# Second-table stages of a two-block transformer kernel: low half parts of the weights moved to GpSimd, modulation rows to VectorE

**Profile.** One profiled execution on the slowest core, in us unless ns is written; L12 is line 12 of the kernel. 1 busy time (PEld: TensorE's weight loads), 2 busy tenths in 40 slices (PEclk: granted clock), 3 DMA queues, 4 the chain that ended last, 5 costly groups with the idle time before them and its releaser, 6 DMA issues.

```text
span 2809.4 us, 53370 instructions
## 1 busy us (share of the span) xinstructions
PE 2724.4 (97%) x16610; PEld 2396.3 (85%) x16610; DVE 2133.0 (76%) x4130; ACT 1322.8 (47%) x2530; POOL 1284.3 (46%) x973
## 2 busy tenths in 40 slices
PE   6999999999999999899999999999999999999998
PEld 6688999999878887799999998788878998776665
DVE  7735996999888886758967898888867544477876
ACT  1115555333455555555564434555555643254553
POOL 4940897666454441005987664544430000154442
PEclk8999999999999999899999999999999999999999
DMA  7634555666666663144554466766644533399994
GB/s 258 217 113 137 179 180 194 203 204 202 228 247 226 238 237 114 56 137 150 181 182 138 166 202 205 263 227 228 233 148 165 181 129 121 116 360 356 356 356 174
DMA packets 179366, 562.52 MB, mean 200 GB/s; under 512 B 16288, under 2 KB 19104, under 8 KB 179120
## 3 DMA queue, kind: packets, MB, share of 16 engines
q1 hardware_dynamic: 176880, 556.86, 57.1%
q10 hardware_dynamic: 2368, 4.19, 0.5%
HBM read 559.94 MB, written 1.05 MB: 200 GB/s over the span
## 4 chain that ended last, share of the span: by engine, by line
PE 78%; PEld 6%; issue 6%; DVE 4%; POOL 2%; ACT 2%; DMA 1%; ACTq 0%; DVEq 0%; PEldq 0%; SPq 0%; POOLq 0%
PE bank L1112 23%; PE bank L1081 20%; PE bank L825 8%; PE bank L1417 7%; PEld bank L1081 6%; PE bank L1061 4%; PE bank L1438 4%; PE bank L884 4%; PE bank L849 1%; POOL arena L2928 1%; PE bank L770 1%; POOL arena L2930 1%; ACT arena L1728 1%; PE bank L1251 1%; DVE a_parts L2460 1%
## 5 line engine op out<-in xcount | busy, mean ns | idle before, releaser
L2880 POOL TENSOR_TENSOR w_parts<-ring,w_parts 128x512 fp32r<-128x512 f32 x512 | 665.3, 1306 | 514.5 <-ACT w_parts L1645 479.8
L1081 PE MATMUL bank<-h_parts,w_parts 128*128 128x256 f32 x6144 | 771.4, 285 | 4.5 <-POOL w_parts L2880 2.3
L1081 PEld LDWEIGHTS bank<-h_parts,w_parts 128*128 128x128 f32 x6144 | 747.5, 192 | 4.8 <-POOL w_parts L2880 2.4
L1645 ACT ACTIVATE w_parts<-ring 128x512 fp32r<-128x512 f32 x512 | 322.8, 631 | 436.5 <-PE bank L1081 435.9
L1112 PE MATMUL bank<-w_parts,a_parts 128*128 128x512 f32 x1536 | 370.3, 397 | 3.5 <-DVE a_parts L2460 3.5
L1112 PE MATMUL bank<-h_parts,a_parts 128*128 128x512 f32 x1536 | 364.1, 392 | 4.4 <-DVE a_parts L2460 4.1
L1112 PEld LDWEIGHTS bank<-h_parts,a_parts 128*128 128x128 f32 x1536 | 285.2, 188 | 75.5 <-DVE a_parts L2460 17.0
L1112 PEld LDWEIGHTS bank<-w_parts,a_parts 128*128 128x128 f32 x1536 | 285.9, 190 | 63.0 <-DVE a_parts L2460 4.5
L825 PE MATMUL bank<-h_parts,w_parts 128*128 128x256 f32 x2304 | 283.4, 285 | 4.1 <-DVE w_parts L2031 4.1
L825 PEld LDWEIGHTS bank<-h_parts,w_parts 128*128 128x128 f32 x2304 | 280.6, 193 | 5.1 <-issue 4.4
L1703 ACT ACTIVATE a_parts<-arena 128x256 fp32r (+1 forms) x256 | 107.0, 418 | 355.7 <-PE bank L1112 355.7
(11 more groups left out here) (399 smaller groups left out, 4257.2 us busy)
## 6 DMA issues: line engine op xcount, KB each, us to landing
ring<-stream SPq DMA_DIRECT2D x594, 512.0 KB, 3.3
arena<-stream SPq DMA_DIRECT2D x105, 1024.0 KB, 7.4
arena<-stream SPq DMA_DIRECT2D x144, 512.0 KB, 4.5
hT<-stream SPq DMA_DIRECT2D x96, 256.0 KB, 3.1
hT<-stream SPq DMA_DIRECT2D x32, 512.0 KB, 4.8
mean<-stream SPq DMA_DIRECT2D x32, 512.0 KB, 4.6
arena<-consts ACTq DMA_DIRECT2D x1, 1536.0 KB, 6.4
xT<-xin ACTq DMA_DIRECT2D x1, 1024.0 KB, 10.6
```

Of the source, the lines that this page charges most:

```text
L1081: mm = pe.matmul(bank[k][:, 0:T], w[:, wp, ws], h_parts[:, hp, 4 * j + q, :], start=(j == 0 and q == 0 and i == 0), stop=(j == 1 and q == ...
L1645: act.activation(w_parts[half % HALVES][:, 0, :], ring[slot_][:, j * 512:(j + 1) * 512], ACT.Copy).then_inc(sem(f"{n}_high"), 1)
L2880: pool.tensor_tensor(w[:, 1, :], ring[(base + k) % RING][:, j * 512:(j + 1) * 512], w[:, 0, :].bitcast(F32), ALU.subtract).then_inc(sem(f" ...
```

**Old kernel.**

- median time: 2817.7 us
- profiled execution, its own time: 2811.54 us
- its span: 2809.4 us
- PE busy over the span: 2724.4 us, 97%
- DVE busy: 2133.0 us, 76%
- ACT busy: 1322.8 us, 47%
- POOL busy: 1284.3 us, 46%
- 719.12 to 1084.85 us: PE, DVE, ACT, POOL busy: 362.50, 303.20, 183.68, 163.24 us of 365.73
- same stretch: granted clock, DMA share: 1.00, 0.64 (228 GB/s)

**Computes.**

```python
def peer(h, w_q, subkeys, u_tab, v_tab):
    ...
        g = jax.nn.softmax(cs.astype(jnp.float32), axis=-1)
        u = u_tab[e]
        a = jax.nn.gelu(jnp.einsum('pd,phkd->phk', xb, u).astype(jnp.float32), approximate=False)
        return jnp.einsum('phk,phkd->pd', g * a, v_tab[e].astype(jnp.float32)).astype(xb.dtype)
...
        mod = c_act @ mod_w[l] + mod_b[l]          # c_act: 1024, mod_w[l]: 1024 x 6144
        sh1, sc1, g1, sh2, sc2, g2 = jnp.split(mod, 6, axis=-1)
...
    kv_mod = c_act @ kv_mod_w + kv_mod_b
```

**Change tried.** POOL makes both low halves of even tiles and the first half of odd tiles; DVE makes the second half of odd tiles. The modulation rows are no longer made on POOL in these stages: DVE makes each as a chain of eight steps on 128x128, `total = w[kk] * c[kk] + total`, with `total` in PSUM (bank 1 or 2), two steps at the head of each tile's work; the last step writes the 128x128 part that TensorE reads. So row i is worked on from tile 4i to 4i+3. Slots of the table are given back to SP by `parts_free`, which TensorE raises after the last matmul of a half; before, they were given back by `low`, raised when the low part was made. The order in which SP issues loads is the same: row c//4 behind tile c, for c % 4 == 3.

```diff
         def v_used(sp, n, c, it=0):
-            sp.wait_ge(sem(f"{n}_low"), it * 2 * V_FIRST + (2 * NK + 2 * (c + 1)))
+            sp.wait_ge(sem(f"{n}_parts_free"), it * 2 * V_FIRST + (DHALVES + 2 * (c + 1)))
...
# TensorE
                         half = 2 * k + e
-                        pe.wait_ge(sem(f"{n}_low"), it * 32 + (2 * NK + half + 1))
+                        if e:
+                            pe.wait_ge(second_low(n, k), it * 8 + (k // 2 + 1))
+                        else:
+                            pe.wait_ge(sem(f"{n}_low"), it * 16 + (2 * NK + k + 1))
...
# DVE
-            def down_low(k, it=0):
-
-                for j in range(2):
-                    half = 2 * k + j
+            def row_down(k, it, c, kk):
+
+                i = k // 4
+                w = mod_buffers(seg)[(j0 + i) % 2][:, kk * P:(kk + 1) * P]
+                total = bank[1 + i % 2][:, 0:P]
+                if kk == 0:
+                    dve.wait_ge(mod_landed[(j0 + i) % 2], it * 32 + 16 * ((j0 + i) // 2 + 1))
+                    dve.tensor_scalar(total, w, c[:, 0:1], None, ALU.mult).then_inc(sem("row_step"), 1)
+                    return
+                dve.wait_ge(sem("row_step"), it * 28 + (7 * (32 * l + i) + kk))
+                if kk == 7:
+                    dve.wait_ge(sem("mod_column"), it * 4 + (j0 + i - n_parts + 1))
+                dve.scalar_tensor_tensor(mod_parts(seg)[i % n_parts] if kk == 7 else total, w, c[:, kk:kk + 1], total, ALU.mult, ALU.add)\
+                   .then_inc(sem("mod_made" if kk == 7 else "row_step"), 1)
+
+            def down_low(k, c, it=0):
+
+                row_down(k, it, c, k % 4 * 2)
+                row_down(k, it, c, k % 4 * 2 + 1)
+                if k % 2:
+                    half = 2 * k + 1
                     dve.wait_ge(sem(f"{n}_high"), it * 32 + (2 * NK + half + 1))
                     w = d_parts[half % DHALVES]
-                    dve.tensor_tensor(w[:, 1, :], v_slot(l, k)[:, j * 512:(j + 1) * 512],
-                                      w[:, 0, :].bitcast(F32), ALU.subtract).then_inc(sem(f"{n}_low"), 1)
+                    dve.tensor_tensor(w[:, 1, :], v_slot(l, k)[:, 512:1024], w[:, 0, :].bitcast(F32), ALU.subtract)\
+                       .then_inc(sem(f"{n}_low_dve"), 1)
                 dve.wait_ge(sem(f"{n}_ahigh"), it * 16 + (k + 1))
                 dve.tensor_tensor(a_parts[:, k % 2, 1, :], W[:, bass.ds(it * 16 + k, 1), :].rearrange("p i t -> p (i t)"),
                                   a_parts[:, k % 2, 0, :].bitcast(F32), ALU.subtract).then_inc(sem(f"{n}_gated"), 1)
...
# POOL
-            for lo, hi, c in ((0, 2, c_b), (2, 8, c2_b if l else c_b)):
-                with pool.Fori(0, hi - lo) as it:
-                    for i in range(4):
-                        j = j0 + 4 * lo + i
-                        mod_pool(pool, seg, i, j, c, it)
+            def down_low(k, it=0):
+
+                for j in range(1 if k % 2 else 2):
+                    half = 2 * k + j
+                    pool.wait_ge(sem(f"{n}_high"), it * 32 + (2 * NK + half + 1))
+                    w = d_parts[half % DHALVES]
+                    pool.tensor_tensor(w[:, 1, :], v_slot(l, k)[:, j * 512:(j + 1) * 512], w[:, 0, :].bitcast(F32),
+                                       ALU.subtract).then_inc(second_low(n, k) if j else sem(f"{n}_low"), 1)
```

More of the change, by code:

```diff
@@ L518, in v_landed_at, with second_low @@
             return 16 * (n + 1)
+        def second_low(n, k):
+            return sem(f"{n}_low_dve" if k % 2 else f"{n}_low_pool")
         def v_used(sp, n, c, it=0):
-            sp.wait_ge(sem(f"{n}_low"), it * 2 * V_FIRST + (2 * NK + 2 * (c + 1)))
+            sp.wait_ge(sem(f"{n}_parts_free"), it * 2 * V_FIRST + (DHALVES + 2 * (c + 1)))
         V_LANDED = [v_landed_at(1, N_V - DRING), v_landed_at(1, N_V - RING)]
@@ L2449, in peer_dve @@
             up_rows_dve(dve, l)
-            def down_low(k, it=0):
-                for j in range(2):
-                    half = 2 * k + j
+            seg = MODS_DOWN[l]
+            j0 = mod_number(seg[0])
+            n_parts = len(mod_parts(seg))
+            def row_down(k, it, c, kk):
[16 more added lines that the diff above has]
+                    half = 2 * k + 1
                     dve.wait_ge(sem(f"{n}_high"), it * 32 + (2 * NK + half + 1))
                     w = d_parts[half % DHALVES]
-                    dve.tensor_tensor(w[:, 1, :], v_slot(l, k)[:, j * 512:(j + 1) * 512],
-                                      w[:, 0, :].bitcast(F32), ALU.subtract).then_inc(sem(f"{n}_low"), 1)
+                    dve.tensor_tensor(w[:, 1, :], v_slot(l, k)[:, 512:1024], w[:, 0, :].bitcast(F32), ALU.subtract)\
+                       .then_inc(sem(f"{n}_low_dve"), 1)
                 dve.wait_ge(sem(f"{n}_ahigh"), it * 16 + (k + 1))
@@ L2461, in down_low @@
                                   a_parts[:, k % 2, 0, :].bitcast(F32), ALU.subtract).then_inc(sem(f"{n}_gated"), 1)
[L2463 to L2467, removed]
+            c1, c2 = cact[:, 0:8], cact[:, 8:16] if l else cact[:, 0:8]
+            for k in range(32):
+                down_low(k, c1)
+            with dve.Fori(0, NK // 16 - 2) as it:
+                for k in range(32, 48):
+                    down_low(k, c2, it)
             dve.wait_ge(sem("sum"), l + 1)
@@ L2885, in peer_pool @@
                     lows(it, k)
[L2887 to L2891, removed]
-            for lo, hi, c in ((0, 2, c_b), (2, 8, c2_b if l else c_b)):
-                with pool.Fori(0, hi - lo) as it:
-                    for i in range(4):
-                        j = j0 + 4 * lo + i
-                        mod_pool(pool, seg, i, j, c, it)
+            def down_low(k, it=0):
[5 more added lines that the diff above has]
+                                       ALU.subtract).then_inc(second_low(n, k) if j else sem(f"{n}_low"), 1)
+            for k in range(16):
+                down_low(k)
+            with pool.Fori(0, NK // 16 - 1) as it:
+                for k in range(16, 32):
+                    down_low(k, it)
         def moe_pool(pool):
@@ L2920, in moe_pool, with mod_pool @@
                     mod_pool(pool, MODS_MOE, i, mod_number(MODS_MOE[0] + i), c_b)
-        def mod_pool(pool, seg, i, j, c_b, it=None):
+        def mod_pool(pool, seg, i, j, c_b):
             buf, part = mod_buffers(seg)[j % 2], mod_parts(seg)[i % len(mod_parts(seg))]
             b3 = buf.rearrange("p (k n) -> p k n", k=DC)
-            step = lambda k: 3 * j + k if it is None else it * 12 + (3 * j + k)
-            pool.wait_ge(mod_landed[j % 2], 16 * (j // 2 + 1) if it is None else it * 32 + 16 * (j // 2 + 1))
+            done = 3 * (j - (sum(hi - lo for lo, hi in MODS_DOWN) if seg == MODS_MOE else 0))
+            pool.wait_ge(mod_landed[j % 2], 16 * (j // 2 + 1))
             pool.tensor_tensor(b3, b3, c_b, ALU.mult).then_inc(sem("mod_step"), 1)
-            pool.wait_ge(sem("mod_step"), step(1))
+            pool.wait_ge(sem("mod_step"), done + 1)
             pool.tensor_tensor(buf[:, 0:512], buf[:, 0:512], buf[:, 512:1024], ALU.add).then_inc(sem("mod_step"), 1)
-            pool.wait_ge(sem("mod_step"), step(2))
+            pool.wait_ge(sem("mod_step"), done + 2)
             pool.tensor_tensor(buf[:, 0:256], buf[:, 0:256], buf[:, 256:512], ALU.add).then_inc(sem("mod_step"), 1)
-            pool.wait_ge(sem("mod_step"), step(3))
+            pool.wait_ge(sem("mod_step"), done + 3)
             n = len(mod_parts(seg))
-            if it is not None:
-                pool.wait_ge(sem("mod_column"), it * 4 + (j - n + 1))
-            elif j - n >= mod_number(seg[0]):
+            if j - n >= mod_number(seg[0]):
                 pool.wait_ge(sem("mod_column"), j - n + 1)
```

**Forecast.** The prediction took TensorE to bound both second-table stages. From 2817.7 us it added 44 us of stalls and took off 14 us of gain, about 2847; it predicted 2846 us, between 2828 and 2862.

**After the run.** Change in run time: +1.1%.

| | time, median | ratio to before, 95% interval |
|---|---|---|
| before | 2817.2 us (4 runs) | |
| after | 2846.0 us (2842.3 to 2852.9, 4 runs) | 1.0113, 1.0100 to 1.0127 |

The kernel became slower by 28.8 us. The profiled executions are 35.0 us apart (spans 2844.4 and 2809.4 us), since the one of before was among its quicker executions (2811.54 us against the median of 2817).

A forecast was written before the change was run, and what follows sets the result against it.

The forecast's parts named there:

- Stalls: Second-table stages: TensorE idles 6.3 to 7 us at each of rows 1 to 3, about 3 at row 4; 44 us both layers.
- a falling clock: TensorE's clock falls after the idle stretches; held only at the high end of the range, with no size of its own.
- Gain: Second-table stages: 5 to 6 us of bubbles gone per layer, 1 to 2 at the start; 14 us over both layers.
- A low half on POOL: GpSimd needs about 1.30 us for one low half in the second-table stages.
- a step of VectorE's chain in PSUM: Each of eight 128x128 steps per group on VectorE takes about 0.40 us, 3.2 us together.
- POOL kept up: Second-table stages: GpSimd's six low halves per group take 7.8 us of 11.2, so it keeps up.
- The rival of the prediction: Row fetches land before VectorE reaches them or are absorbed; no stall, only the 14 us gain: 2804 us; chance of faster 0.06.

**Why the prediction was right, and where two of its terms were off.**

**The cause.** The kernel became slower because, in the first 20 tiles of each of the two stages, TensorE stands idle while a modulation row (one serves four tiles) is fetched: 6.74, 5.59 and 5.67 us at the first three such rows, each time with a slow clock behind it. The change made VectorE need row i before the activation low part of tile 4i, and at the same time made the load of that row wait until TensorE had ended tile 4i-1. With rows 1 to 4 fetched four tiles earlier, and nothing else changed, the kernel took 2792.1 us against 2846.0 with the change and 2816.7 before. With only the release of the slots of the first 16 tiles put back to the moment the low parts are made, it took 2804.8 us. With the late release alone, in the kernel before, it took 2811.3 us. So the late release, and with it a ring of tiles held until TensorE is done, costs nothing by itself; it is the late release together with a row that VectorE needs first.

**The total.** 2846 us was predicted and 2846.0 measured. That the two agree so closely is luck: the terms of the prediction add up to 2847.7, and both terms were too small and cancelled.

**Stalls: predicted 44 us, measured 52 to 54.** The prediction took, in each stage, 6.3 to 7 us of idle TensorE at rows 1, 2 and 3 and 3 us at row 4. The trace shows 6.74, 5.59, 5.67 and 1.35 us idle in the first stage and 5.91, 5.49, 5.96 and 1.39 in the second, 38.1 in all, so the idle time was sized some 6 us too high, row 4 by half. Left out of the sum was the clock: after such an idle stretch the granted clock is 0.50, the lower of its two levels (1.2 GHz), for some 4 us in the first case and some 6 and 3 in the next two (estimates from the mean granted clock), and the first 24 matmuls took 7.79, 8.52 and 7.27 us where 5.73 is usual, 6.4 us in this stage and 6.1 in the other. The groups of tiles 4 to 19 took 26.5 and 25.9 us more in the two stages than at the undisturbed rate of 11.15 us a group; of these 52 us, idle time and slow clock behind the long stalls make 50.6. Fetching the rows early gave back 54.0 us by medians. The prediction had named a falling clock only as a reason for its upper bound. The Trainium skill (TensorE: Matmul & The Clock Gate, the section "HAM oscillation — how this bites in real kernels") describes waits for a DMA between bursts of matmuls, after which each burst starts cold. The trace agrees, with the 0.50 above.

**Gain: predicted 14 us, measured 16 in the two stages and 24.6 by medians.** With the stalls out of the way the rest of the change is worth 2816.7 - 2792.1 = 24.6 us by medians, and 18.7 by the two traces (2809.4 and 2790.7). Of the 18.7, some 16 lie in the two stages, where the prediction had put them: TensorE worked 365.7 and 364.9 us on them before and 358.4 and 358.9 with the rows ahead (13.3 less), and the pause before its first matmul of a stage, counted from the last column of the stage ahead, fell from 5.75 and 5.66 us to 3.88 and 4.86 (2.7 less). Before, the matmuls sat idle for activation low parts for 7.6 us and the weight loads for 21.5, in part at the same time; with the rows ahead neither waited for one. So place, direction and, by the traces, the size were near. The other 2.7 us of the 18.7 lie outside the stages that the change touches, and the 5.9 us by which medians and traces differ can't be placed: one profiled execution of before lies that far under its median. Two things were not separated by a run. The low parts came late before while VectorE had all eight weight halves of a group and POOL its long row operations; the change took away both. And the kernel before was never given its rows early; with the late release alone it took 5.4 us less, with an interval that just reaches no change. So how much of the 24.6 us belongs to the split of the work itself stays open.

**Costs taken for the new work.** A low half on POOL was put at 1.30 us and took 1.30; a step of VectorE's chain in PSUM at 0.40 and took 0.35, with 0.39 from one start to the next. POOL kept up, as forecast: before 232 of its 384 halves it waited for the high part from ScalarE.

**The rival of the prediction**, rows that land before VectorE reaches them, at 2804 us, did not hold for the change as it stands: VectorE waited 10.25 us for the first such row. It is what the kernel does when the rows are sent for earlier, only lower, at 2792.1.

**What to carry to other kernels.**

When work moves from an engine off the path to one whose program order leads to the matmuls, look at when its inputs are asked for: a load that was early enough for a side engine can be late by its whole fetch for the new one. Follow the loop "TensorE ends a tile, a slot is released, the load is issued, the next part waits for it" through the shallowest stretch of the ring, here the first 20 of 128 tiles, since the steady part can be free of gaps and the kernel still be slower. Price each idle stretch of TensorE with the slow clock behind it, which added 6.4 us to 19 us of idle time in the first stage here.

**What the runs showed that was not expected.**

- The slow clock after an idle stretch did not follow the length of the stretch, between 2.9 and 6.7 us. With the rows fetched one tile earlier TensorE idled 4.12, 4.03 and 3.85 us in the first stage and its next 24 matmuls took 7.25, 7.31 and 7.34 us; in the second it idled 3.79, 2.90 and 2.92 us and they took 7.33, 8.50 and 8.54. With the change as it stands, 6.74, 5.59 and 5.67 us idle were followed by 7.79, 8.52 and 7.27. Behind the 2.90 us the granted clock was 0.50 to 0.52 for 6 us of unbroken matmuls. With the release of the slots put back, 2.54 us idle were followed by 5.78 at a granted clock of 1.00, and 1.26 us by 6.17, also at 1.00, so the 6.17 is not the clock's doing. Fetching the rows one tile earlier gave back idle time and little of the clock.
- With the change, VectorE's own low half of 128x512, 0.68 us when POOL is idle, had a median of 1.16 to 1.23 us beside POOL's 1.30 us halves, and the activation low part reached 1.5 from 0.42. The chain steps, with one operand in PSUM and one in SBUF, stayed at 0.34 to 0.36 us in all 448 instances. The Trainium skill (SBUF — State Buffer, the section "SBUF: two separate sides") tells of a port pair that a VectorE instruction with two inputs in SBUF and a GpSimd instruction that reads SBUF lock against each other for the whole instruction. These durations agree with it.
- Moving only the release of the slots to TensorE, in the kernel before, did not slow it: 0.9984 (0.9967 to 1.0000). Whether the small gain is real stays open.
